# Issuing the mLSTM layer's weight units from GpSimd's queue instead of the sync engine's

### What does this kernel compute?

```python
def swiglu(h, w_gate, w_up, w_down):
    return (jax.nn.silu(h @ w_gate) * (h @ w_up)) @ w_down

def mlstm_mixer(h, w_in, conv_w, conv_b, gate_b, head_g, w_out):
    proj = h @ w_in
    qk, v, o, g = jnp.split(proj, [2 * A_QK, 2 * A_QK + A_V, 2 * A_QK + 2 * A_V], axis=-1)
    qk = jax.nn.silu(causal_conv(qk, conv_w, conv_b)).astype(jnp.float32)
    ...
    _, hs = lax.scan(step, init, (qc, kc, vc, ic, bc))
    ...
    hs = hs * jax.nn.sigmoid(o.astype(jnp.float32))
    return hs.astype(h.dtype) @ w_out

def reference(x, ...):
    for i in range(DEPTH):
        f1 = swiglu(rmsnorm(x, g[0]), ffn_w_gate[i, 0], ffn_w_up[i, 0], ffn_w_down[i, 0])
        x = x + 0.5 * rmsnorm(f1, g[1])
        hm = rmsnorm(x, g[2])
        y = mixer(hm)
        x = x + rmsnorm(y, g[3])
        f2 = swiglu(rmsnorm(x, g[4]), ffn_w_gate[i, 1], ffn_w_up[i, 1], ffn_w_down[i, 1])
        x = x + 0.5 * rmsnorm(f2, g[5])
    return x
```

### Which lines change?

Of the 33 mLSTM units the first four are still issued by the sync engine. The others are issued by GpSimd, each after the same wait on `lo_split`, and signal new semaphores `own_landed`. The sync engine, after those first four, loads the pads and two gains and then waits for and fills the 22 deep slots one after another. Three of GpSimd's loads stand ahead of its clearing of `m_k`, `m_max` and `m_v`, the others behind it.

```diff
+        own_landed = [sem(f"own_landed{r}") for r in range(RING)]
...
         def slot_of(u):
 
+            if u < B_M + RING:
+                return raw[:, u % RING, :], raw_landed[u % RING], 16 * (u // RING)
             if u < B_DEEP:
-                return raw[:, u % RING, :], raw_landed[u % RING], 16 * (u // RING)
+                return raw[:, u % RING, :], own_landed[u % RING], 16 * ((u - B_M) // RING)
...
-            for u in range(B_M, B_DEEP):
-                if u == B_M + M_GATE + 4:
-
-                    sp.wait_ge(unit_used, B_M)
-                    sp.dma_start(pads[:, :, :], pads_d).then_inc(pads_landed, 16)
-                    load_gain(0)
-                    load_gain(1)
-                if u == B_M + M_V1:
-                    load_lap(0, 4)
-                if u == B_M + M_O + 3:
-                    load_lap(4, 8)
-                if u == B_M + M_O + 4:
-                    load_lap(8, 10)
-                if u == B_M + M_O + 6:
-                    load_lap(10, 12)
-                if u == B_M + M_O + 7:
-                    load_lap(12, 14)
+            for u in range(B_M, B_M + RING):
                 load_unit(u, stream[u - B_M])
-            load_lap(14, DEEP)
+            sp.wait_ge(unit_used, B_M)
+            sp.dma_start(pads[:, :, :], pads_d).then_inc(pads_landed, 16)
+            load_gain(0)
+            load_gain(1)
+            load_lap(0, DEEP)
...
+            def load_own(u):
+
+                slot, landed, _ = slot_of(u)
+                pool.wait_ge(lo_split, u - RING + 1)
+                pool.dma_start(slot, stream[u - B_M]).then_inc(landed, 16)
+
             pool.wait_ge(selected, 2)
+            for u in range(B_M + RING, B_M + 2 * RING - 1):
+                load_own(u)
             pool.wait_ge(unit_used, B_M)
             pool.memset(m_k[0][DQK:P, :, :], 0.0).then_inc(region_zero, 1)
...
             pool.memset(m_v[:, :, :, DV:DV1], 1.0).then_inc(region_zero, 1)
-
+            for u in range(B_M + 2 * RING - 1, B_DEEP):
+                load_own(u)
```

### Where does the old version spend its time?

How to read it: one execution, slowest core, us unless ns; L and a number is a source line. 1 busy time by engine, 2 the same in 40 slices (tenths; PEclk the granted TensorE clock), 3 DMA queues, 4 the chain that set the end, 5 groups by cost and what they waited for, 6 DMA issues and landing times.

```text
span 849.4 us, 9558 instructions; the slowest of 8 cores (844.4 to 849.4 us)
## 1 busy us (share of the span) xinstructions
PE 806.4 (95%) x3583; PEld 650.2 (77%) x3583; DVE 559.8 (66%) x698; ACT 467.4 (55%) x636; POOL 7.9 (1%) x23
## 2 busy tenths in 40 slices
PE   6999999999999999979999798999999998879995
PEld 5888888888888888868888696788778887656663
DVE  5574444444443232248479678999889998778997
ACT  6442222222222222235555658888888888778685
POOL 0000000000000000010000001000000000000000
PEclk9999999999999999989999999999999999989999
DMA  8423222222224332223366959999999999999992
GB/s 227 155 86 113 90 88 96 96 99 100 100 87 125 101 98 86 100 75 100 127 196 199 299 184 325 319 338 320 341 318 338 326 337 324 333 329 336 325 340 74
DMA packets 50798, 170.94 MB, mean 201 GB/s; under 512 B 5432, under 2 KB 8760, under 8 KB 50752
## 3 DMA queue, kind: packets, MB, share of 16 engines
q1 hardware_dynamic: 50752, 170.33, 61.0%
HBM read 170.05 MB, written 0.26 MB: 201 GB/s over the span
## 4 chain that ended last, share of the span: by engine, by line
PE 81%; DVE 9%; ACT 4%; issue 2%; DMA 2%; SPq 0%; DVEq 0%; ACTq 0%
PE ps L1591 72%; PE ps L1597 3%; DVE w_lo L1077 2%; PE ps L1886 2%; ACT w_hi L675 1%; DMA raw<-stream 1%; PE ps L1715 1%; PE ps L1904 1%; DVE tail_lo L1077 1%; PE ps L1704 1%; DVE xt L1400 1%; DVE tb L1216 1%; DVE m_q L1216 1%; ACT fold L935 0%; PE ps L1626 0%
## 5 line engine op out<-in xcount | busy, mean ns | idle before, releaser
L1077 DVE TENSOR_TENSOR w_lo<-raw,w_hi 128x1024 fp32r<-128x1024 f32 (+1 forms) x114 | 135.0, 1204 | 83.8 <-ACT w_hi L675 82.8
L1591 PE MATMUL ps<-x_hi,w_hi 128*128 128x512 f32 x392 | 154.2, 393 | 6.9 <-DVE x_lo L1104 6.8
L675 ACT ACTIVATE w_hi<-raw 128x1024 fp32r<-128x1024 f32 (+1 forms) x114 | 115.6, 1037 | 78.8 <-PE ps L1591 69.2
L1591 PE MATMUL ps<-x_lo,w_hi 128*128 128x512 f32 x392 | 153.5, 392 | 0.0
L1591 PE MATMUL ps<-x_hi,w_lo 128*128 128x512 f32 x392 | 153.5, 392 | 0.0
L1591 PEld LDWEIGHTS ps<-x_hi,w_hi 128*128 128x128 f32 x392 | 74.3, 189 | 22.5 <-issue 7.3
L1591 PEld LDWEIGHTS ps<-x_lo,w_hi 128*128 128x128 f32 x392 | 74.2, 189 | 15.7
L1591 PEld LDWEIGHTS ps<-x_hi,w_lo 128*128 128x128 f32 x392 | 74.3, 190 | 15.5
L1591 PE MATMUL ps<-w_hi,xs_hi 128*128 128x512 f32 (+1 forms) x180 | 74.1, 412 | 6.8 <-DVE w_lo L1077 5.0
L1591 PE MATMUL ps<-w_hi,xs_lo 128*128 128x512 f32 (+1 forms) x180 | 71.3, 396 | 0.0
L1591 PE MATMUL ps<-w_lo,xs_hi 128*128 128x512 f32 (+1 forms) x180 | 71.2, 396 | 0.0
(11 more groups left out here) (282 smaller groups left out, 1457.7 us busy)
## 6 DMA issues: line engine op xcount, KB each, us to landing
raw<-stream SPq DMA_DIRECT2D x69, 512.0 KB, 11.4
deep_mix<-stream SPq DMA_DIRECT2D x54, 512.0 KB, 18.0
raw<-gate_up SPq DMA_DIRECT2D x41, 512.0 KB, 4.1
deep_x<-stream SPq DMA_DIRECT2D x36, 512.0 KB, 16.2
deep_x_hi<-stream SPq DMA_DIRECT2D x36, 512.0 KB, 17.1
deep_x_lo<-stream SPq DMA_DIRECT2D x36, 512.0 KB, 17.3
spare<-stream SPq DMA_DIRECT2D x18, 512.0 KB, 17.1
raw<-down SPq DMA_DIRECT2D x16, 512.0 KB, 3.9
```

The lines of the kernel that those rows point to most:

```text
L675: act.activation(hi[:, at, cols], src[:, cols], ACT.Copy).then_inc(hi_split, 1)
L1077: dve.tensor_tensor(lo[:, at, cols], src[:, cols], hi[:, at, cols].bitcast(F32), ALU.subtract).then_inc(lo_split, 1)
L1591: ins = pe.matmul(dst, lhs, rhs, start=start and n == 0, stop=stop and n == 2)
```

### How long did it take before?

| | us |
|---|---|
| median of 3 executions | 858.73 (855.46 to 914.87) |
| span of the profiled execution, slowest core | 849.4 (cores: 844.4 to 849.4) |
| PE busy | 806.4 (95%) |
| DVE busy | 559.8 (66%) |
| ACT busy | 467.4 (55%) |
| POOL busy | 7.9 (1%) |
| HBM read | 170.05 MB, 201 GB/s over the span |
| chain of waits | PE 81%, DVE 9%, ACT 4%, issue 2%, DMA 2% |

### What was predicted before the run?

After the mLSTM layer it took TensorE to bind the kernel, with the weight stream close behind. The terms summed to -4.6 + 1.6 = -3 us, so 858.7 - 3 = 856 us, range 848 to 867.

### What happened to the run time?

The kernel needs nearly the same time, 0.32% more.

The kernel after took 858.59 us against 856.30 us (medians of 20 executions each): ratio 1.0032, with a 95% interval from 1.0020 to 1.0043. That is 0.32% slower, or 2.7 us (0.0032 x 856.30), a small loss but clear of the noise. The profiled execution took 861.83 us. (The ratio leaves out disturbed executions and the medians do not, so the two differ slightly.) One correction to the description ahead: there are 24 deep slots, as the list `FIRST_LAP` has them, not 22.

The account below looks back on a forecast made before the run.

Parts of the forecast that it names:

- The deep slots fill somewhat earlier: Second half of the kernel: the earlier filling of the deep slots was given nothing, as it hardly waits for data.
- With a queue of its own: Output-gate unit issued at 474.28: its 10.45 us landing about halves; most of PE's 4.6 us idle goes, summed as -4.6.
- GpSimd's own cost of issuing: Last, short mLSTM units: with four ring slots, slower issue to landing reaches them; 1 to 2 us allowed, 1.6 summed.
- The second half hardly waits for data: From 440 us to the end ScalarE waits only 7.2 us for landings into raw; earlier deep data was given nothing.

### Why was the prediction wrong?

**The outcome.** I forecast 3 us faster (856 of 858.7 us, range 848 to 867). The kernel became 0.32% slower, 2.7 us (858.59 against 856.30). The level lies in the range, and within 2% was the likeliest case, but the direction was wrong.

**The main cause.** The change does more than give GpSimd some loads. In the old queue each deep transfer also waited until the mLSTM units ahead of it had got their slots. Freed of them, the sync engine on the slowest core starts four 512 KB transfers at 411.19 us, ahead of the mLSTM unit numbered 11 (at 413.94), which takes 10.00 us to land. It starts six more from 504.36 us on, the first just ahead of the last unit (at 504.70), which takes 10.94 us. Before, these units took 3.2 to 3.5 and 3.2 to 5.5 us, over the cores. TensorE's busy time, averaged over the cores, falls by 1.8 us from 410 to 430 us and by 1.1 us from 510 to 530 us, and its granted clock from 1.00 to 0.96 and from 0.96 to 0.90. With only these two places put back on the sync engine and 19 units left to GpSimd, the ratio to the kernel before was 0.9967 instead of 1.0032. With only the places moved and no load on GpSimd, and four transfers instead of one ahead of the last unit, it was 1.0103. So the order is enough to make the loss. At unit 11 the order alone took 0.8 us of TensorE's busy time, not 1.8.

**"The deep slots fill somewhat earlier, but the second half hardly waits for data, so I give that nothing."** This is the step that failed. I priced only what earlier data is worth to their readers, not what the transfers take from the short-ringed mLSTM units beside them. Against the kernel before, the ratio was 1.0009 (0.9999 to 1.0019) with the early burst alone, 1.0023 with the late one alone, and 0.9967 with neither. I left out the clock as well: in the stretches of the waits TensorE's granted clock fell too, which by my estimate from those clocks cost 2.2 us per core beside the 2.7 us of busy time.

**"With a queue of its own, such a unit should land in about half the 10.45 us, so most of the 4.6 us of idle PE goes."** Also wrong. The output-gate units issued from 472 to 484 us landed after 7.2 us in both kernels (mean over the cores of each core's median), and the late one on the profiled core took 9.75 us. I laid the 10.45 us to ten deep transfers around the unit, but six of them had landed by 469.51 us, before it was issued at 474.28; four were under way. PE's busy time from 470 to 490 us rose by 0.6 us on average. I also read the 4.6 us off the one core with the longest such wait; the mean idle time of that stretch was 2.5 us. The wait was in good part for bandwidth that the deep transfers use: with six of them held back, the same units landed after 4.7 us through the same queue of GpSimd, and about half of TensorE's idle time there went. The Trainium skill, "DMA: Bandwidth & Descriptors", section "Issuing engines are not separate DMA queues", says that transfers of all issuing engines interleave on the same 16 DMA engines and that issuing from several saves only sequencer time. The landings of these units agree: 7.2 and 7.2 us.

**"GpSimd's own cost of issuing", 1 to 2 us.** The issuing was not what made the kernel slower. An issue took 0.53 us on GpSimd, and with 19 units there and both bursts away the kernel was 0.33% faster than before. That the term's size lies near the loss is luck. What GpSimd's queue adds behind a burst is not settled: unit 11 landed after 9.4 us on average through it, and after 8.1 us with all on the sync engine. The Trainium skill, "SBUF — State Buffer", section "SBUF: two separate sides", tells in its note on the trap by which VectorE blocks DMA that GpSimd cannot write the descriptors of its transfers while VectorE runs in a 2-port mode. No run here shows that: with the six deep transfers held back, the landings of 4.4 us on the slowest core came with VectorE busy 13.35 of 20 us.

**"The second half hardly waits for data."** Right for the two kernels (ScalarE's waits for landings from 530 to 855 us are 0 to 3.9 us in total on each core, before and after), but thinner than it read: six deep transfers held for 28 to 41 us cost 0.89% against the same kernel without the hold. The DMA engines were busy throughout there, at 338 GB/s from 550 to 570 us, and that left little room to make up for late transfers.

**What stays open.** Why four of the eight cores lose in the profiled execution, and others in other ones, was not tested. The record shows a pattern: in 16 of the 20 executions of the kernel after, the four slowest cores are one of each pair of neighbours (0 and 1, 2 and 3, 4 and 5, 6 and 7), and the two of a pair lie 7.2 us apart on average. In the kernel before, timed beside the runs, that is so in 18 of 23 executions with 3.9 us; with both bursts away the difference is 1.9 us. The offset between the late unit's issue and the first transfer of the burst does not explain it, as it was 0.33 to 0.36 us on every core. Nor is it shown where all of the 0.33% comes from that is gained with 19 units in GpSimd's queue and both bursts away. The slowest core gains some 2.8 us and the mean over the cores 1.6 us (846.7 to 845.1), and TensorE's busy time from 470 to 490 us explains 0.5 us of it.

### What carries over to other kernels?

A shared queue is also a brake. Before splitting it, list for each transfer what held it back only by its place in line, and where it will start without that; then look for the reader with the shallowest ring just behind that point. Here a second issuing engine freed loads from another's waits, but not from its bytes: with the DMA engines busy, order decided, and a prefetch that nobody needs soon belongs behind the load that is needed next. On several cores, read the wait to be removed on all of them, since the slowest shows the worst case and not the typical one. And read the granted clock beside the busy time: a wait that lets the clock fall costs more than its own length.

### What did the hardware show that I had not expected?

A transfer from GpSimd's queue got no share of its own beside the sync engine's. On core 3 of the kernel after, unit 11 was issued 2.75 us behind the first of the four deep transfers and landed at 423.94 us. This is the DMA view of that moment:

```profile
deep_x<-stream SPq DMA_DIRECT2D x4, 512.0 KB, 8.1
raw<-stream POOLq DMA_DIRECT2D x1, 512.0 KB, 10.0
```

The slowest of the four took 11.2 us from an issue at about 412.5, so it landed at about 423.7: the unit came last, as it would have in one queue. (With all on the sync engine unit 11 took 6.2 to 9.9 us over the cores.) The packets show why. Of GpSimd's queue (`q0`) not one started between 414 and 419 us, and the unit's all came after. The DMA view of core 3, 414 to 419 us and then 419 to 424 us (packets, MB, share):

```profile
q1 hardware_dynamic: 352, 1.26, 105.3%
```

```profile
q0 software_dynamic: 269, 1.02, 70.3%
q1 hardware_dynamic: 139, 0.49, 28.5%
```

On the eight cores the first data packet of unit 11 started 3.1 to 5.5 us after its issue; that of unit 17, issued with nothing else under way, 1.2 to 1.3 us after. The Trainium skill, "DMA: Bandwidth & Descriptors", section "SWDGE vs HWDGE vs iDMA", says that each DMA engine goes round-robin between the queues of the two kinds of issue. Taken as equal shares from the issue on, that would have brought the unit in well ahead of the last deep one; the measurement does not show it. What held the packets back stays open. It was not VectorE, at least at first: on core 3 VectorE stood still for 2.24 us up to 415.88 us, 1.9 us of it after the unit's issue and so longer than the 1.2 us that a lone transfer's first packet took (start us, us, what, and the idle time before it):

```profile
415.88 0.68 DVE L1332 TENSOR_TENSOR m_e<-ps,rs 40x512 f32<-40x512 f32 x1 [2.24 <-ACT rs L706]
```
